# Zero-padded attention keys, a later sine and cosine, and a new deal of the modulation loads in a two-block transformer kernel

## The chip, the core and the metric

The kernel runs on one core of a Trainium2 chip. The metric is the device time of one execution in microseconds (us); lower is better.

## What is computed

The input x has 256 tokens of 2,048 channels. The first block runs two layers, which the kernel's text calls l = 0 and l = 1:

```python
h = rmsnorm(x, norm_g[l])
proj = einsum('bsd,de->bse', h, w_in[l])      # split into 12 parts
ya = swa_attention(...)    # sliding window, 8 heads, 2 key heads of width 128
yb = mla_attention(...)    # 4 heads: a part of width 128 and a rotary part of width 64
yc = diff_attention(...)   # 4 heads, two components of width 64 each: a0 - lam * a1
y = concat(ya * silu(a_g), yb * silu(b_g), yc * silu(c_g))
x = x + einsum('bse,ed->bsd', y, w_out[l])
```

Two of its score products contract over 64 channels only: MLA's rotary part (`einsum('bqhd,bkd->bhqk', qr, k_r)`) and both components of the diff attention (`einsum('bqhcd,bkhcd->bhcqk', qb, k)`). The second block has an attention and delta-rule mixer and a mixture of experts. It first scales and shifts its input by a modulation vector, the product of silu(c) with a matrix `ada_w_2` of 96 MB.

## The kernel before

**Units and pieces.** Each layer of the first block is 16 units: 12 of the input projection (512 columns each, in the order 5, 6, 11, 7, ...) and 4 of the output projection. Unit numbers below are places in this order. Unit 2 is the narrow one (192 columns, `REST`, 4 pieces), the others have 8 pieces. For a piece ScalarE rounds the weights (L2561, `w_hi`), GpSimd takes the remainder (L2252, `w_lo`), and TensorE multiplies with both (L2329 `by_hi`, L2340 `by_lo`). Steps of the attention (transposes L2297, scores L2386, L2389 and L2391, products) are set between the pieces of later units by a table. Behind unit 2, TensorE runs MLA's projections (L2297, then L2423), for which VectorE must have normed two parts of the projection (`mla_norm`: L2809, L2853).

**The ring and its queue.** Weights come in halves of 2 MB into slots 0 to 2 of a ring of four. Slot 3 is cut into two places of 1 MB for `ada_w_2`: load h goes to place h % 2, and its issue waits until load h - 2 has been used. SyncE issues everything in one list, `HALVES.order`: a half of a unit, the late loads of the unit before, the unit's other half, its first loads.

**Modulation.** VectorE uses a load in four multiply-and-sum instructions (L2988, `mods`). `ADA_LOADS[l][u]` says how many loads belong to each unit, and they stand in VectorE's own program among the attention steps; `mla_norm(l)` stands behind the loads of units 0 and 1. The column sums of later units' loads lie in banks that TensorE needs, so a unit from the seventh on begins with a wait for VectorE:

```python
def bank_free():
    v = sums(u)
    if u >= 7:
        pe.wait_ge(ada_used, ADA_FIRST[l][u])
```

**The seam of the blocks.** When the loads are all used, VectorE makes scale and shift columns of the sums (L2962, L2964). SyncE waits for them (`mod_cols`), issues thirteen small constants, and then the first two halves of the second block's first projection. VectorE adds the residual of each quarter of x (`add_x`, L3024); ScalarE takes its squares (L2674, L2677); from these comes the second block's norm (L1084 to L1090), then TensorE's scaled transposes (L380) and the first piece (L394). ScalarE, VectorE and TensorE each run their instructions in the order written.

## Time and profile before

| | before |
|---|---|
| time, median of 3 runs | 2343.66 us (2342.98 to 2345.35) |
| the profiled execution: its time, its span | 2343.04 us, 2341.3 us |
| mean granted TensorE clock | 0.983 of full |
| TensorE busy | 2210.2 us, 94% |
| VectorE, ScalarE, GpSimd busy | 930.6, 854.1, 958.3 us |
| bytes moved, mean rate | 718.65 MB, 307 GB/s |
| first block, by its rows | from 0 to about 887 us |

The span runs from the first instruction to the last of one profiled execution; its own time is 1.7 us more. A clock of 1.00 in a stretch is the level of 2.4 GHz.

### The profile page before, as it was taken

To read this page: it belongs to the slowest core of one execution; us is meant where nothing else is said; L and a number is where in the kernel's file an instruction comes from. 1 tells how busy PE (TensorE), PEld (TensorE's weight loads), DVE (VectorE), ACT (ScalarE), POOL (GpSimd) and SP (SyncE) were. 2 spreads that over 40 slices of the span, in tenths; PEclk is the share of its full clock that TensorE was granted. 3 is DMA by queue.
4 is the path that set the end of the run, shared out by engine and by line. 5 is a ranking of instruction groups with operands and counts; after the bars stand their busy time and mean duration, and the time that the engine had idled before them with its cause. 6 is when DMAs were issued, how large, how long until landed. Compare 5 with 4: busy or idle time off the path is not lost.

```text
span 2341.3 us, 31074 instructions
## 1 busy us (share of the span) xinstructions
PE 2210.2 (94%) x11961; PEld 1473.9 (63%) x11961; DVE 930.6 (40%) x2033; ACT 854.1 (36%) x1621; POOL 958.3 (41%) x763
## 2 busy tenths in 40 slices
PE   6999999999999997999999989999999999999996
PEld 5678788877877876878777764444444444444442
DVE  5565654456554484263437431222222222222223
ACT  4344555534555543443436531211111112121111
POOL 5577777977677696975544730000000000000000
PEclk9999999999999998999999989999999999999998
DMA  7877556878855674442324369999999999999995
GB/s 299 326 310 303 231 207 258 346 318 344 328 227 223 230 278 165 170 152 80 133 85 180 129 293 423 428 428 427 428 429 428 429 429 428 428 429 429 428 428 245
DMA packets 64589, 718.65 MB, mean 307 GB/s; under 512 B 7648, under 2 KB 8288, under 8 KB 14816
## 3 DMA queue, kind: packets, MB, share of 16 engines
q1 hardware_dynamic: 62688, 714.32, 74.6%
q10 hardware_dynamic: 1792, 2.84, 0.3%
q8 instruction: 73, 1.20, 0.2%
q14 instruction: 36, 0.29, 0.0%
HBM read 712.91 MB, written 4.22 MB: 306 GB/s over the span
## 4 chain that ended last, share of the span: by engine, by line
issue 41%; PE 16%; DVE 2%; POOL 1%; ACT 1%; DMA 1%; DVEq 0%; POOLq 0%; ACTq 0%
PE bank L394 5%; PE bank L448 2%; PE bank L404 2%; PE bank L458 1%; POOL weight_ring_parts L2252 1%; DMA weight_ring<-in_w_in_dram 1%; PE bank L545 0%; PE bank L654 0%; PE bank L553 0%; PE bank L550 0%; PE bank L497 0%; PE bank L499 0%; PE bank L380 0%; PE bank L490 0%; ACT w_hi_parts L2561 0%
## 5 line engine op out<-in xcount | busy, mean ns | idle before, releaser
L2252 POOL TENSOR_TENSOR weight_ring_parts<-weight_ring,w_hi_parts 128x512 fp32r<-128x512 f32 (+2 forms) x736 | 931.4, 1301 | 372.6 <-ACT w_hi_parts L2561 370.1
L2561 ACT ACTIVATE w_hi_parts<-weight_ring 128x1024 fp32r<-128x1024 f32 (+2 forms) x368 | 377.7, 1042 | 389.3 <-PE bank L2340 189.3
L1559 POOL TENSOR_TENSOR rms_out<-rms_in,minus_half 128x2 f32<-128x2 f32 x2 | 1.4, 697 | 963.7 <-DVE rms_in L1905 950.7
L2988 DVE SCALAR_TENSOR_TENSOR weight_ring<-weight_ring,bank 128x512 f32<-128x512 f32 x384 | 241.4, 683 | 82.5 <-DMA weight_ring<-in_ada_w_dram 81.6
L1642 PE MATMUL bank<-weight_ring,qk_t 128*64 128x512 f32 x1024 | 229.2, 603 | 15.7 <-DMA weight_ring<-in_expert_w_up_dram 15.7
L2329 PE MATMUL bank<-w_hi_parts,h_t_parts 128*128 128x512 f32 (+1 forms) x768 | 214.1, 403 | 12.2 <-ACT w_hi_parts L2561 12.1
L2329 PE MATMUL bank<-w_hi_parts,x_res_parts 128*128 128x512 f32 (+1 forms) x768 | 200.9, 386 | 0.0
L2340 PE MATMUL bank<-weight_ring_parts,h_t_parts 128*128 128x512 f32 (+1 forms) x768 | 194.1, 381 | 0.0
L1642 PEld LDWEIGHTS bank<-weight_ring,qk_t 128*64 128x64 f32 x1024 | 77.3, 139 | 164.7 <-issue 164.7
L2329 PEld LDWEIGHTS bank<-w_hi_parts,h_t_parts 128*128 128x128 f32 x768 | 134.8, 191 | 42.3 <-issue 15.2
L2329 PEld LDWEIGHTS bank<-w_hi_parts,x_res_parts 128*128 128x128 f32 x768 | 142.1, 191 | 30.1
L2340 PEld LDWEIGHTS bank<-weight_ring_parts,h_t_parts 128*128 128x128 f32 x768 | 140.7, 189 | 28.9
L1883 DVE TENSOR_TENSOR dist<-dist_masked,bank 128x512 f32<-128x512 f32 x16 | 11.0, 688 | 351.9 <-PE bank L1642 351.9
L1868 DVE SCALAR_TENSOR_TENSOR qk_t<-bank,slot_gate,proj 128x512 f32<-128x512 f32 x64 | 48.1, 751 | 241.0 <-PE bank L1673 241.0
L1739 ACT ACTIVATE p_t<-bank 128x512 f32<-128x512 f32 x16 | 9.6, 597 | 345.1 <-PE bank L1655 345.1
L1642 PE MATMUL bank<-w_hi,qk_t 128*64 128x512 f32 x256 | 115.9, 607 | 11.9 <-DMA h_t<-in_expert_w_up_dram 11.9
L1591 PE MATMUL bank<-p_buf,y 128*128 128x128 f32 x1024 | 122.5, 279 | 4.2 <-ACT qk_t L1718 3.1
L1591 PEld LDWEIGHTS bank<-p_buf,y 128*128 128x128 f32 x1024 | 118.2, 194 | 7.2 <-ACT qk_t L1718 5.9
L1642 PE MATMUL bank<-h_t,qk_t 128*64 128x512 f32 x256 | 116.1, 607 | 0.0
L1642 PE MATMUL bank<-proj,qk_t 128*64 128x512 f32 x512 | 112.7, 593 | 1.4 <-DMA proj<-in_expert_w_up_dram 1.4
L1673 PE MATMUL bank<-weight_ring,p_t 128*64 128x512 f32 x512 | 113.0, 594 | 0.8 <-ACT p_t L1739 0.8
L1718 ACT ACTIVATE qk_t<-bank,conv_w_t 128x128 f32<-128x128 f32 x256 | 94.5, 456 | 18.7 <-PE bank L1591 18.7
(482 smaller groups left out, 3341.1 us busy)
## 6 DMA issues: line engine op xcount, KB each, us to landing
weight_ring<-in_w_in_dram SPq DMA_DIRECT2D x64, 2048.0 KB, 8.7
weight_ring<-in_ada_w_dram SPq DMA_DIRECT2D x96, 1024.0 KB, 7.6
weight_ring<-in_expert_w_gate_dram SPq DMA_DIRECT2D x32, 2048.0 KB, 26.9
weight_ring<-in_expert_w_up_dram SPq DMA_DIRECT2D x32, 2048.0 KB, 18.2
weight_ring<-in_expert_w_down_dram SPq DMA_DIRECT2D x32, 2048.0 KB, 23.9
weight_ring<-in_w_out_dram SPq DMA_DIRECT2D x24, 2048.0 KB, 8.9
proj<-in_expert_w_gate_dram SPq DMA_DIRECT2D x16, 2048.0 KB, 26.8
proj<-in_expert_w_up_dram SPq DMA_DIRECT2D x16, 2048.0 KB, 16.1
```

The source lines that it names most:

```text
L394: mm(bank[2 * (v % 2) + t][:, 0:width], part[:, k, t * P:(t + 1) * P], w[:, n, :], start=first and part is hi and n == 0, stop=False)
L404: last = mm(bank[2 * (v % 2) + t][:, 0:width], hi[:, k, t * P:(t + 1) * P], w[:, n, :], start=False, stop=end and n == len(ks) - 1)
L1591: last = mm(ps[:, i * P:(i + 1) * P], H[:, t, k * P:(k + 1) * P], m.gm[:, t, :], start=t == 0, stop=t == TT - 1)
L1642: last = mm(bank[side][s, :], m.xg[:, 8 * j + k, s], weights(hu + e, 8)[:, k, :], start=j == 0 and k == 0, stop=j == 1 and k == 7)
L1673: last = mm(bank[4 + n % 2][s, :], m.hidt[:, f, s], weights(hu + e, 4)[:, f, c * U:(c + 1) * U], start=f == 0, stop=f == 3)
L1718: last = A_(m.xg[:, k, :], bank[2 + (tx.n - 1) % 2][:, i * P:(i + 1) * P], ACT.Identity, scale=m.gsc2[:, k:k + 1], bias=m.shc2[:, k:k + 1])
L1868: V.scalar_tensor_tensor(m.ye[:, c], bank[4 + n % 2][:, :], m.slot_gate[:, :], m.g2[:, c], ALU.mult, ALU.mult).then_inc(m.dn_copied, 1)
L2252: last = nc.gpsimd.tensor_tensor(weights(split, True)[:, at], weights(split, False)[:, at], rounded(split)[:, at].bitcast(f32), ALU.subtract)
L2329: nc.tensor.matmul(bank[2 * (v % 2) + t][:, 0:width], part(k, t), w[:, n, :], start=first and part is hi and n == 0, stop=False)
L2340: last = nc.tensor.matmul(bank[2 * (v % 2) + t][:, 0:width], hi(k, t), w[:, n, :], start=False, stop=end and n == len(ks) - 1)
L2561: A_(rounded(split), weights(split, False), ACT.Copy).then_inc(w_hi_ready, 1)
L2988: ins = V.scalar_tensor_tensor(w, w, 1.0, c_sums, ALU.mult, ALU.mult, accum_out=mod_parts[:, ph % 4, at:at + 1])
```

## The change

It has four parts. (1) Keys of width 64 are stored in tiles of 128 rows whose other 64 rows are zero: MLA's rotary key twice (`KEY_M`), the diff keys once for each component (`KEYS_D`). The scores then contract over 128 rows, and the queries are read whole. VectorE clears the other rows, and the copies out of PSUM are made in two halves. (2) ScalarE computes sine and cosine behind the copy of the first unit's sums rather than ahead of the first unit's last pieces. (3) `ADA_LOADS` is dealt anew (50 loads in layer 0, 46 in layer 1, before 48 and 48), and the opening's order is written out in `ADA_OPENING`. (4) The second block's first weight halves go to slots 2 and 0, and they are issued ahead of `mod_cols` and of the constants.

```diff
-ADA_LOADS = ((4,) * 7 + (2,) * 5 + (0, 4, 4, 2), (4,) * 7 + (2,) * 5 + (0, 4, 4, 2))
+ADA_LOADS = ((2, 5, 3, 5, 5, 5, 5) + (2,) * 5 + (0, 4, 4, 2), (4, 4, 3, 4, 5, 4, 4) + (2,) * 5 + (0, 4, 4, 0))
+ADA_OPENING = ((), ((0,), (1,)), ((2, 3, 4),), ((5, 6, 7), (8, 9, 10)))
...
+KEY_M = (15, 4)
+KEYS_D = (4, 8)
+ROWS = (slice(0, 64), slice(64, 128))
...
-                self.order += mine if l + s == 0 else mine[0:1] + late + mine[1:2]
+                if l == 0 and s < len(ADA_OPENING):
+                    for key, loads in zip(mine, ADA_OPENING[s] or ((), ())):
+                        self.order += [key] + [("a", h) for h in loads]
+                    late = [("a", h) for h in range(ADA_OPENING[s][-1][-1] + 1, ADA_FIRST[0][s + 1])] if s else []
+                    continue
+                self.order += mine[0:1] + late + mine[1:2]
...
-                self.take(("w2", p, j), j, ("piece", Q2 + 8 * p + 4 * j + 4), count, user)
+                self.take(("w2", p, j), (1 - j if p + j else 2), ("piece", Q2 + 8 * p + 4 * j + 4), count, user)
...
+    sp.dma_start(m.fn_late, a["final_norm"][D // 2:D].rearrange("(a n) -> a n", a=1).partition_broadcast(P)).then_inc(m.fn_in, 16)
...
+    for j in (0, 1):
+        half(("w2", 0, j), w[ORDER2[0], j], U)
     sp.wait_ge(m.mod_cols, 2)
-    sp.dma_start(m.fn_late, a["final_norm"][D // 2:D].rearrange("(a n) -> a n", a=1).partition_broadcast(P)).then_inc(m.fn_in, 16)
...
+        if p == 0:
+            continue
...
                 tok = slice(t * P, (t + 1) * P)
                 if kind == "M":
-                    q = slice(64 * (h % 2), 64 * (h % 2) + 64)
-                    parts = (QK[:, 5 + h, tok], QK[:, 9 + h, :]), (QK[q, 13 + h // 2, tok], QK[q, 15, :])
-                    for n, (x, y) in enumerate(parts[::-1] if t else parts):
+                    parts = (QK[:, 5 + h, tok], QK[:, 9 + h, :]), (QK[:, 13 + h // 2, tok], QK[:, KEY_M[h % 2], :])
+                    for n, (x, y) in enumerate(parts):
                         last = nc.tensor.matmul(out, x, y, start=n == 0, stop=n == 1)
                 elif kind == "D":
-                    q = slice(64 * comp, 64 * comp + 64)
-                    last = nc.tensor.matmul(out, QK[q, h, tok], QK[q, 4 + h, :], start=True, stop=True)
+                    last = nc.tensor.matmul(out, QK[:, h, tok], QK[:, KEYS_D[comp] + h, :], start=True, stop=True)
...
         def mla_norm(l):
...
+            act.wait_ge(angles_ready, 2)
...
-                for i, dst in ((0, QK[:, 0:2, :]), (2, QK[:, 4:6, :])):
-                    to(i)
-                    copy(dst, psTA[:, :])
+                to(0)
+                copy(QK[:, 0:2, :], psTA[:, :])
+                to(2)
+                act.wait_ge(ta_ready, ta.next())
+                for c, r in enumerate(ROWS):
+                    last = A_(QK[r, KEYS_D[c]:KEYS_D[c] + 2, :], psTA[r, :], ACT.Copy)
+                last.then_inc(ta_copied, 1)
...
-                act.wait_ge(angles_ready, 1)
-                A_(sinT[:, :, :], dist[:, 0, 0:64].rearrange("p (t n) -> p t n", t=TT), ACT.Sin).then_inc(setup_a, 1)
...
+                if l + p == 0:
+                    act.wait_ge(angles_ready, 1)
+                    A_(sinT[:, :, :], dist[:, 0, 0:64].rearrange("p (t n) -> p t n", t=TT), ACT.Sin).then_inc(setup_a, 1)
...
+            for c in (0, 1):
+                V.memset(QK[ROWS[1 - c], KEY_M[c], :], 0.0)
...
-                copy(QK[:, 15, :], psTD[:, 0:S])
+                dve.wait_ge(td_ready, tdr.next())
+                for c, r in enumerate(ROWS):
+                    last = V.tensor_copy(QK[r, KEY_M[c], :], psTD[r, 0:S])
+                last.then_inc(td_copied, 1)
+                td_c.next()
...
             elif kind == "prep_d":
                 copy(QK[:, 2:4, :], psTD[:, :])
+                for c in (0, 1):
+                    V.memset(QK[ROWS[1 - c], KEYS_D[c]:KEYS_D[c] + 4, :], 0.0)
                 after(l, u, kind, arg, 0)
-                copy(QK[:, 6:8, :], psTD[:, :])
+                dve.wait_ge(td_ready, tdr.next())
+                for c, r in enumerate(ROWS):
+                    last = V.tensor_copy(QK[r, KEYS_D[c] + 2:KEYS_D[c] + 4, :], psTD[r, :])
+                last.then_inc(td_copied, 1)
+                td_c.next()
...
-                link(V.tensor_tensor(distm[:, :, :], distm[:, :, :], dist[:, :, :], ALU.add))
+                V.tensor_tensor(distm[:, :, :], distm[:, :, :], dist[:, :, :], ALU.add).then_inc(angles_ready, 1)
+                dve.wait_ge(angles_ready, 2)
```

On SyncE, the first rows of the list behind the loads of x, before (`in_w_in` are weight halves of units 0 and 1, `in_w_in_rest` the narrow unit, `in_ada_w` the modulation loads):

```order
L2174 DMA weight_ring<-in_w_in_dram 128x4096 x2
L2203 DMA weight_ring<-in_ada_w_dram 128x2048
L2183 DMA ada_sums<-c_silu_scratch 128x512
L2183 DMA ada_part<-c_silu_scratch 128x512
L2203 DMA weight_ring<-in_ada_w_dram 128x2048
L2189 DMA y<-in_mla_w_uq_dram 128x3x768
L2190 DMA qk_t<-in_mla_w_ukv_dram 128x2x1024
L2174 DMA weight_ring<-in_w_in_dram 128x4096
L2203 DMA weight_ring<-in_ada_w_dram 128x2048 x2
L2174 DMA weight_ring<-in_w_in_dram 128x4096
L2203 DMA weight_ring<-in_ada_w_dram 128x2048 x2
L2174 DMA weight_ring<-in_w_in_rest_dram 128x3072
```

and of the change:

```order
L2188 DMA weight_ring<-in_w_in_dram 128x4096 x3
L2217 DMA weight_ring<-in_ada_w_dram 128x2048
L2197 DMA ada_sums<-c_silu_scratch 128x512
L2197 DMA ada_part<-c_silu_scratch 128x512
L2188 DMA weight_ring<-in_w_in_dram 128x4096
L2217 DMA weight_ring<-in_ada_w_dram 128x2048
L2203 DMA y<-in_mla_w_uq_dram 128x3x768
L2204 DMA qk_t<-in_mla_w_ukv_dram 128x2x1024
L2188 DMA weight_ring<-in_w_in_rest_dram 128x3072
L2217 DMA weight_ring<-in_ada_w_dram 128x2048 x3
L2188 DMA weight_ring<-in_w_in_dram 128x4096
L2217 DMA weight_ring<-in_ada_w_dram 128x2048 x3
```

Both halves of unit 1 now stand ahead of the second modulation load, and the narrow unit's ahead of the third.

On VectorE, in layer 0 at units 5 and 6, before (`weight_ring` rows are the modulation instructions, `row_rec` and `proj` rows finish MLA's heads, `qk_t` rows copy diff queries and keys):

```order
L2936 RECIPROCAL row_rec<-row_sum 128x2
L2941 SCALAR_TENSOR_TENSOR proj<-bank,row_rec,proj 128x128 x2
L2982 COPY bank<-ada_sums 128x512
L2988 SCALAR_TENSOR_TENSOR weight_ring,router_w<-weight_ring,bank 128x512 x3
L2936 RECIPROCAL row_rec<-row_sum 128x2
L2941 SCALAR_TENSOR_TENSOR proj<-bank,row_rec,proj 128x128 x2
L2988 SCALAR_TENSOR_TENSOR weight_ring,router_w<-weight_ring,bank 128x512 x5
L2797 COPY qk_t<-bank 128x512
L2988 SCALAR_TENSOR_TENSOR weight_ring,router_w<-weight_ring,bank 128x512 x6
L2797 COPY qk_t<-bank 128x512
L2988 SCALAR_TENSOR_TENSOR weight_ring,router_w<-weight_ring,bank 128x512 x2
```

and of the change:

```order
L3018 SCALAR_TENSOR_TENSOR weight_ring,router_w<-weight_ring,bank 128x512 x4
L2966 RECIPROCAL row_rec<-row_sum 128x2
L2971 SCALAR_TENSOR_TENSOR proj<-bank,row_rec,proj 128x128 x2
L3012 COPY bank<-ada_sums 128x512
L3018 SCALAR_TENSOR_TENSOR weight_ring,router_w<-weight_ring,bank 128x512 x3
L2966 RECIPROCAL row_rec<-row_sum 128x2
L2971 SCALAR_TENSOR_TENSOR proj<-bank,row_rec,proj 128x128 x2
L3018 SCALAR_TENSOR_TENSOR weight_ring,router_w<-weight_ring,bank 128x512 x5
L2815 COPY qk_t<-bank 128x512
L2908 MEMSET qk_t 64x1024 x2
L3018 SCALAR_TENSOR_TENSOR weight_ring,router_w<-weight_ring,bank 128x512 x6
L2912 COPY qk_t<-bank 64x512 x2
```

The copy of the keys becomes two of 64 rows, two clearings of 64 by 1,024 come ahead, and the list holds more modulation rows.

On VectorE, at the end of layer 1, before (`x_res<-x_res,bank` are the residual sums `add_x`):

```order
L2988 SCALAR_TENSOR_TENSOR weight_ring,router_w<-weight_ring,bank 128x512 x8
L3007 TENSOR_TENSOR proj<-x_res,h_t 128x512 x2
L3014 SCALAR_TENSOR_TENSOR proj,sum_sq_x<-proj 128x512 x2
L3024 TENSOR_TENSOR x_res<-x_res,bank 128x512 x2
L2988 SCALAR_TENSOR_TENSOR weight_ring,router_w<-weight_ring,bank 128x512 x8
L2962 TENSOR_REDUCE router_w<-router_w 128x48
L2964 TENSOR_TENSOR conv_w_t<-router_w,small_all 128x16 x2
L2964 TENSOR_TENSOR delta_squares<-router_w,small_all 128x16
L3007 TENSOR_TENSOR proj<-x_res,p_buf 128x512 x2
L3014 SCALAR_TENSOR_TENSOR proj,sum_sq_x<-proj 128x512 x2
```

and of the change:

```order
L3018 SCALAR_TENSOR_TENSOR weight_ring,router_w<-weight_ring,bank 128x512 x8
L2992 TENSOR_REDUCE router_w<-router_w 128x48
L2994 TENSOR_TENSOR conv_w_t<-router_w,small_all 128x16 x2
L2994 TENSOR_TENSOR delta_squares<-router_w,small_all 128x16
L3037 TENSOR_TENSOR proj<-x_res,h_t 128x512 x2
L3044 SCALAR_TENSOR_TENSOR proj,sum_sq_x<-proj 128x512 x2
L3054 TENSOR_TENSOR x_res<-x_res,bank 128x512 x2
L3037 TENSOR_TENSOR proj<-x_res,p_buf 128x512 x2
L3044 SCALAR_TENSOR_TENSOR proj,sum_sq_x<-proj 128x512 x2
```

The reduction and the columns made of it stand ahead of `add_x` of the third quarter now, and eight modulation rows behind it are gone.

## Rows read from the trace of the kernel before

**Rows 1.** The page, part 1: busy time, share of the span, instructions.

```profile
PE 2210.2 (94%) x11961; PEld 1473.9 (63%) x11961; DVE 930.6 (40%) x2033; ACT 854.1 (36%) x1621; POOL 958.3 (41%) x763
```

**Rows 2.** Timeline of the opening: start, length, engine, row, [idle before, what ended it].

```profile
38.94 0.26 ACT L2698 ACTIVATE sin_t<-dist 128x64 f32<-128x64 f32 x1 [8.71 <-DVE dist L2793]
...
39.35 1.28 ACT L2706 ACT_TABLE_LOAD   x1
...
41.94 1.99 PE L2329 MATMUL bank<-w_hi_parts,h_t_parts 128*128 128x512 f32 x4 [4.77 <-ACT w_hi_parts L2561]
...
46.29 0.69 DVE L2988 SCALAR_TENSOR_TENSOR weight_ring<-weight_ring,bank 128x512 f32<-128x512 f32 x1
...
50.24 1.25 ACT L2598 ACTIVATE proj<-bank,rms_out 128x512 f32<-128x512 f32 x2
```

**Rows 3.** Timeline of TensorE, units 1 and 2 of layer 0.

```profile
62.35 1.98 PE L2329 MATMUL bank<-w_hi_parts,h_t_parts 128*128 128x512 f32 x4 [2.23 <-ACT w_hi_parts L2561]
...
75.90 1.03 PE L2329 MATMUL bank<-w_hi_parts,h_t_parts 128*128 128x192 f32 x8
...
86.59 0.60 PE L2297 MATMUL bank<-cst,proj 128*128 128x128 f32 x4
```

**Rows 4.** Timeline of VectorE around the MLA norm of layer 0.

```profile
78.40 0.68 DVE L2988 SCALAR_TENSOR_TENSOR weight_ring<-weight_ring,bank 128x512 f32<-128x512 f32 x1
...
81.06 0.24 DVE L2809 TENSOR_SCALAR rms_in<-sum_sq 128x2 f32<-128x2 f32 x2 [1.97 <-ACT rope_q L2608]
...
82.44 2.77 DVE L2853 TENSOR_SCALAR proj<-proj,rms_out 128x384 f32<-128x384 f32 x4 [1.14 <-POOL rms_out L2241]
```

**Rows 5.** Timeline of TensorE around scores: diff (L2389), sliding window (L2391), MLA (L2386).

```profile
223.58 1.07 PE L2340 MATMUL bank<-weight_ring_parts,h_t_parts 128*128 128x512 f32 x4
224.57 1.13 PE L2389 MATMUL bank<-qk_t 64*128 64x256 f32 x4
...
226.66 1.07 PE L2329 MATMUL bank<-w_hi_parts,x_res_parts 128*128 128x512 f32 x4
...
309.65 1.07 PE L2340 MATMUL bank<-weight_ring_parts,h_t_parts 128*128 128x512 f32 x4
310.56 1.02 PE L2391 MATMUL bank<-qk_t 128*128 128x256 f32 x4
...
312.36 1.08 PE L2329 MATMUL bank<-w_hi_parts,x_res_parts 128*128 128x512 f32 x4
...
158.48 1.07 PE L2340 MATMUL bank<-weight_ring_parts,h_t_parts 128*128 128x512 f32 x4
...
162.44 1.09 PE L2329 MATMUL bank<-w_hi_parts,x_res_parts 128*128 128x512 f32 x4
```

**Rows 6.** Table by window, core 0: busy time, clock, DMA share, GB/s.

```profile
132.00:166.00 34.00, 34.00 (x159) 27.12 (x158) 16.55 (x49) 15.72 (x23) 26.37 (x22) 1.00 1.02 428
```

**Rows 7.** Timeline of SyncE, VectorE, TensorE at the start of unit 7.

```profile
199.25 0.33 SPq L2203 DMA_DIRECT2D weight_ring<-in_ada_w_dram  x1
...
209.51 0.68 DVE L2988 SCALAR_TENSOR_TENSOR weight_ring<-weight_ring,bank 128x512 f32<-128x512 f32 x1
...
211.76 1.07 PE L2329 MATMUL bank<-w_hi_parts,h_t_parts 128*128 128x512 f32 x4
```

**Rows 8.** Timeline of the end of the first block, by engine.

```profile
870.97 0.50 DVE L2962 TENSOR_REDUCE router_w<-router_w 128x48 f32<-128x192 f32 x1
...
872.32 1.27 DVE L2964 TENSOR_TENSOR delta_squares<-router_w,small_all 128x16 f32<-128x16 f32 x1
...
889.68 2.95 ACT L2561 ACTIVATE w_hi_parts<-weight_ring 128x1024 fp32r<-128x1024 f32 x3 [14.34 <-DMA weight_ring<-in_w_in_dram]
...
868.53 1.16 PE L2329 MATMUL bank<-w_hi_parts,y_parts 128*128 128x512 f32 x4 [1.69 <-ACT w_hi_parts L2561]
...
885.21 2.07 PE L2340 MATMUL bank<-weight_ring_parts,y_parts 128*128 128x512 f32 x4 [2.16 <-POOL weight_ring_parts L2252]
...
896.93 3.36 PE L380 MATMUL bank<-p_t,proj 128*128 128x128 f32 x14 [9.65 <-DVE p_t L1090]
```

14 lines of the change are left out of this document (7 added, 7 removed).

## The prediction

> **What bounds the kernel now.** I read the page first. TensorE is busy for 94% of the span [rows 1], so a gain must come from TensorE's own work or from the few places where it stands still. Next I read TensorE's timeline of the first block for rows with an idle time in brackets. The change touches three places: the opening (waits of 4.77 and 2.23 us [rows 2, 3]), the start of units 7 and later, where no wait shows [rows 7], and the seam of the blocks (waits of 1.69, 2.16 and 9.65 us [rows 8]). Behind a wait the clock is low for a while: the first four matmuls after 4.77 us take 1.99 us, against the 1.07 us of other groups, and the next four do the same. I count that as 2 x 0.9, about 1.7 us for each wait that is removed or added [rows 2, 5]. Behind the seam no part of the change acts, and I count the rest as it is. Last I read the scores, where TensorE isn't idle and yet loses time [rows 5].
>
> **Opening, ahead of unit 2.** ScalarE waits for VectorE's angles before sine at 38.94, then loads its table and rounds; TensorE waits 4.77 us for that rounding [rows 2]. Behind the sums of unit 0 the wait is gone: 4.77 + 1.7 = 6.5 us. The second wait, 2.23 us at 62.35, is for the rounding of a weight half that came late; in the new queue that half stands ahead of the second modulation load: 2.23 + 1.7 = 3.9 us. Together TensorE is 10.4 us earlier at the end of the narrow unit, at 76.2 in place of 86.59 [rows 3].
>
> **Opening, behind unit 2.** TensorE can't keep this. VectorE's first modulation instruction comes 6.94 us after the end of cosine (39.35 to 46.29), since distances and lambda stand between. Now cosine ends later: unit 0's copies end at 51.49, less 6.5 is 45.0, plus a table load of 1.28 and 0.5 for the two functions gives 46.8 [rows 2]. So the first modulation instruction comes at 53.7, 7.4 us later. Ahead of the norm stand seven loads in place of eight. Bounds for their end: seven loads of four instructions of 0.68 with no wait give 53.7 + 19.0 = 72.7; the pace of before (46.29 to 79.08 for eight, 4.1 each [rows 2, 4]) gives 82.4. The waits for loads stay, because load h is issued only after h - 2 is used, but one half less stands between them: I take 80.7, nearer the pace of before. From the norm's first row to its last is 4.15 us (81.06 to 85.21 [rows 4]); its wait of 1.97 for ScalarE's squares goes, since these now come early. TensorE resumes at 84.85 in place of 86.59: 1.7 us, less some low clock behind a wait that is now 8.6 us. **I take a gain of 1.3**, between 0 (82.4 + 4.15 = 86.55) and 10.4 (72.7 + 4.15 = 76.9).
>
> **Padded keys.** From the last ordinary group ahead to the second behind, diff scores take 226.66 - 223.58 = 3.08 us. Sliding-window scores, which have 128 rows and as many matmuls, take 1.80 from their start (310.56 to 312.36), and 0.91 for the group ahead, 2.71. The MLA scores with twice the matmuls take 162.44 - 158.48 = 3.96 [rows 5]. A window matmul costs (1.80 - 0.91)/4 = 0.22, so MLA without a change of shape would be 0.91 + 8 x 0.22 + 0.91 = 3.6. There are 16 groups of diff scores and 8 of MLA: 16 x 0.37 + 8 x 0.36 = **8.8 us gained**. Bounds: nothing, if the loss belongs to something else, and 10. On VectorE it adds two clearings of 64 x 1024 for each layer (at most two 512-column instructions of 0.68 each, 2.7 us for both [rows 2]), small ones for MLA, and one more copy of at most 0.7. VectorE is busy 16.55 of 34 us in this stretch [rows 6], which hides them unless it is behind in its modulation, below.
>
> The Trainium skill speaks on both sides here. "TensorEngine Tiling (Array Packing)", Key Properties, says that changing the tiling mode drains TensorE; that agrees with the 0.37. "TensorE: Matmul & The Clock Gate", Why this matters for your kernels, says that matmuls of few rows placed in distinct row groups run at the same time, which would speak against padding: with two of four diff matmuls hidden the old form would be 0.44 us cheaper than 128 rows, and padding would cost 16 x 0.44 = 7. The trace disagrees: the old form is 0.37 dearer, and the matmuls of one diff group all read the same 64 rows.
>
> **Layer 0's modulation.** Units 3 to 6 now carry 5 loads each, and unit 7 begins only when 30 have been used, not 28. Before, the last needed instruction ends at 210.19 and unit 7 starts at 211.76 without a wait: 1.6 us of slack [rows 7]. Two more loads fall due. The last load before was issued at 199.25 and used up by 210.19, 10.9 us with two under way, 5.5 each; but that is also what four in a unit of 21.8 us ask for (eight pieces of three groups of 0.91 [rows 5]), so it doesn't show what the queue can do. The opening's 4.1 each would bring five in 20.5 us and cost nothing; 5.5 each would be 5.6 late for each unit and soon over 8. Nearer the opening's pace, I put the last use at about 213 where TensorE, some 1.3 us ahead from the opening and up to 2.9 from MLA's scores, would be ready at 208 to 210.5: a wait of 2.5 to 5. VectorE and the loads have part of that lead too, so I take the lower end, 2.3, and 1.7 of clock. Between 132 and 166 the DMA engines have a share of 1.02 at 428 GB/s [rows 6]: a fifth load there delays something by 1 MB/428 GB/s = 2.45 us, most of it inside VectorE's idle time. MLA's scores and outputs, which stand behind these rows on VectorE, may wait below 1 us. **I take a loss of 4**, bounds 0 and 8. In layer 1 the first seven units carry 28 as before, and unit 15 has none; I charge nothing.
>
> **The seam.** ScalarE waits 14.34 us for the first weight half of the second block, which stands behind the constants, and rounds it until 892.6; only then come its squares, VectorE's norm and TensorE at 896.93 [rows 8]. With the halves first, the rounding is done before TensorE's last matmuls end at 887.28. VectorE's residual sum (about 1.3) puts the squares at 888.6 in place of 892.6, 4.0 earlier, of which VectorE's own share of the squares leaves **3.7 gained**. Against that, the columns (870.97 to 873.59, 2.6 us [rows 8]) now stand ahead of VectorE's third residual sum. ScalarE's squares and roundings are queued behind this sum; the wait of 1.69 at 868.53 becomes 4.3, and as GpSimd sets the pace at the block's end (2.16 at 885.21), this isn't made good: **2.6 lost**. Net 1.1. The thirteen constants come about 1 us later, and their readers are many microseconds away.
>
> **Sum.** 1.3 + 8.8 - 4 + 1.1 = 7.2. The profiled execution took 2343.04 us (span 2341.3), so 2335.8; the median of the runs, 2343.66, is 0.6 higher, and I say 2336. A measurement of this kernel tells about 0.2%, 4.7 us.
>
> **The rivals.** (a) The opening's gain comes through whole: the modulation loads run without waits, TensorE resumes at 76.9. For it: the queue has no weight half to bring between 60 and 75 besides unit 3's. Against: VectorE's waits for loads before. It adds 8.4: 2328. (b) Padding gives nothing, and the 0.37 belongs to the change of source and columns: 2345.2. Against: window scores have the same change of source and don't show it. (c) The slower one: modulation in layer 0. Four loads more than four per unit, in a stretch with the DMA engines full, delay weights or modulation by 2.45 each, 9.8 in all; with five waits at 1.7 of clock and the 2.3 at unit 7 this is 20.6 in place of 4, and gives 2353. It decides against the change once the stalls of units 3 to 7 exceed 4 + 7.2 = 11.2 us. Against it: VectorE is half idle even where the DMA engines are full [rows 6], and the queue brought a load each 4.1 us in the opening beside as many weights. (d) The change of columns at the seam and the layer-0 waits both come at their upper end (8 in place of 4, no net gain in place of 1.1): 2341, within 0.2%.
>
> **Chances.** Forecast 0.57, its own range 2332 to 2340; (a) 0.13; (b) 0.11; (c) 0.09; (d) 0.10. The range 2326 to 2344 leaves out (c), most of (b) and a part of (a). Faster by over 0.2% (below 2339): 0.54 of the forecast, 0.13 of (a), 0.03 of (b), together 0.70. Slower (above 2348.4): (c), 0.09, and 0.01 of (b). Within: the rest, 0.20.
>
> **What would show it.** TensorE: no row with a wait near 41.94 and 62; the narrow unit from about 65.5 to 76; then a wait of 8 to 9 us, the first L2297 transposes near 85. Scores of every kind with 128 rows, 2.7 us from group to group around diff scores. A wait of about 2 us at the first row of unit 7 in layer 0. At the seam, a wait of about 4.3 in place of 1.69 in unit 15, and about 6 in place of 9.65 ahead of L380. It would be wrong if score groups still took 3.08, if the wait behind the narrow unit were missing or over 11 us, or if layer 0 had waits in units 3 to 6.

## The result, and where the time went

The changed kernel is slower. Its median is 2351.96 us (17 runs, 2347.24 to 2358.62) where the kernel before takes 2345.06 us beside it (17 runs, 2341.56 to 2348.25): ratio 1.0028, 95% interval 1.0020 to 1.0036. I had forecast 2336, 7.7 below the median that I knew then, with a range up to 2344. The profiled execution took 2352.25 us, its span is 2349.6, 8.3 more than before. TensorE is busy for about as long as before (the page, part 1; it answers to [rows 1]):

```profile
PE 2206.1 (94%) x11961; PEld 1482.2 (63%) x11961; DVE 944.3 (40%) x2047; ACT 856.6 (36%) x1624; POOL 957.2 (41%) x763
```

Since TensorE's instructions stand in the same order in both kernels, the same instruction can be looked up in both traces. The table gives its start (us from the span's start); the last two columns are what each stretch, from the row above to this row, takes more or less than before. Line numbers are those of the kernel before.

| what starts there | before | changed | stretch | difference |
|---|---|---|---|---|
| narrow unit | 75.90 | 65.74 | from 0 | -10.2 |
| second part of MLA's projection (L2423) | 101.65 | 106.67 | opening, behind it | +15.2 |
| first piece of unit 8, layer 0 | 241.61 | 256.20 | units 3 to 7, layer 0 | +9.6 |
| second unit of layer 1, first pieces | 479.76 | 493.65 | rest of layer 0, unit 0 of layer 1 | -0.7 |
| second part of MLA's projection, layer 1 | 529.48 | 539.58 | units 1 and 2, layer 1 | -3.8 |
| a piece late in layer 1's attention | 706.32 | 711.87 | attention of layer 1 | -4.6 |
| scaled transposes, second block (L380) | 896.93 | 900.63 | seam | -1.9 |
| the experts' router (L779) | 1379.99 | 1389.19 | mixer of the second block | +5.5 |
| one of the last matmuls | 2328.37 | 2336.99 | experts | -0.6 |

**The opening.** First VectorE, ScalarE and GpSimd around sine, from the timeline of the changed kernel, then VectorE's last modulation row ahead of the norm, the norm, and TensorE. They answer to [rows 2 to 4].

```profile
44.24 1.25 ACT L2610 ACTIVATE proj<-bank,rms_out 128x512 f32<-128x512 f32 x2
...
46.80 0.26 ACT L2731 ACTIVATE sin_t<-dist 128x64 f32<-128x64 f32 x1
...
44.04 1.25 DVE L2810 TENSOR_TENSOR p_buf<-p_buf 128x64 f32<-128x64 f32 x1
...
47.23 1.93 DVE L3081 TENSOR_SCALAR dist<-p_buf,pos_col 128x256 f32<-128x256 f32 x2 [0.72 <-ACT cos_t L2732]
...
41.42 18.76 POOL L2266 TENSOR_TENSOR weight_ring_parts<-weight_ring,w_hi_parts 128x512 fp32r<-128x512 f32 x14
...
58.33 0.69 DVE L3018 SCALAR_TENSOR_TENSOR weight_ring<-weight_ring,bank 128x512 f32<-128x512 f32 x1
...
84.85 0.68 DVE L3018 SCALAR_TENSOR_TENSOR weight_ring<-weight_ring,bank 128x512 f32<-128x512 f32 x1
...
86.83 4.76 DVE L2871 TENSOR_SCALAR proj<-proj,rms_out 128x384 f32<-128x384 f32 x4 [1.13 <-POOL rms_out L2255]
...
86.76 8.40 POOL L2266 TENSOR_TENSOR weight_ring_parts<-weight_ring,w_hi_parts 128x384 fp32r<-128x384 f32 x7
...
88.88 2.02 PE L2354 MATMUL bank<-weight_ring_parts,h_t_parts 128*128 128x192 f32 x8 [13.17 <-POOL weight_ring_parts L2266]
...
91.65 0.69 PE L2311 MATMUL bank<-cst,proj 128*128 128x128 f32 x2 [0.75 <-DVE proj L2871]
```

The same stretch before: GpSimd ahead of and behind its pause, the same angle instruction inside the pause, one of the lambda instructions behind it, and GpSimd beside the norm.

```profile
29.45 7.68 POOL L2252 TENSOR_TENSOR weight_ring_parts<-weight_ring,w_hi_parts 128x512 fp32r<-128x512 f32 x6
41.88 15.05 POOL L2252 TENSOR_TENSOR weight_ring_parts<-weight_ring,w_hi_parts 128x512 fp32r<-128x512 f32 x12 [4.75 <-ACT w_hi_parts L2561]
...
38.45 0.22 DVE L2792 TENSOR_TENSOR p_buf<-p_buf 128x64 f32<-128x64 f32 x1
...
43.21 1.20 DVE L3059 TENSOR_TENSOR lam<-lam,small_all 128x1 f32<-128x1 f32 x1
...
82.37 2.10 POOL L2252 TENSOR_TENSOR weight_ring_parts<-weight_ring,w_hi_parts 128x384 fp32r<-128x384 f32 x2
```

GpSimd now works from 30 to 70 us without a pause. One angle instruction of VectorE (44.04, L2810) takes 1.25 us; before, in GpSimd's pause (37.1 to 41.9), it took 0.22. Distances and lambda take 11.1 us from the end of cosine (47.20) to the first modulation row (58.33), and not 6.94 [rows 2]. Seven loads are used by 85.53, 3.9 us each. The norm's four multiplications take 4.76 us, not 2.77 [rows 4]: GpSimd's remainders now run beside all of them, where before two stood beside their start. TensorE stands still for 13.17 us inside the narrow unit, because GpSimd has its root for the norm ahead of the last remainders, and it starts the transposes at 91.65 in place of 86.59 [rows 3].

**Units 4 to 7 of layer 0.** ScalarE's wait for weights, SyncE's queue, and TensorE's waits, from the timelines of the changed kernel; they answer to [rows 7].

```profile
148.53 2.01 ACT L2573 ACTIVATE w_hi_parts<-weight_ring 128x1024 fp32r<-128x1024 f32 x2 [9.95 <-DMA weight_ring<-in_w_in_dram]
...
140.62 4.25 SPq L2217 DMA_DIRECT2D weight_ring<-in_ada_w_dram  x2
...
144.91 0.43 SPq L2188 DMA_DIRECT2D weight_ring<-in_w_in_dram  x1
...
149.64 1.20 PE L2343 MATMUL bank<-w_hi_parts,h_t_parts 128*128 128x512 f32 x4 [2.19 <-ACT w_hi_parts L2573]
...
178.66 1.99 PE L2399 MATMUL bank<-qk_t 128*128 128x256 f32 x8 [1.44 <-DVE p_buf L2924]
...
224.30 0.68 DVE L3018 SCALAR_TENSOR_TENSOR weight_ring<-weight_ring,bank 128x512 f32<-128x512 f32 x1
...
225.04 2.07 PE L2343 MATMUL bank<-w_hi_parts,h_t_parts 128*128 128x512 f32 x4 [4.33 <-DVE weight_ring L3018]
```

SyncE waits from 140.62 to 144.87 for a place for modulation loads, and a weight half stands behind them in the same queue: ScalarE gets a half only at 148.53, after 9.95 us, and TensorE waits 2.19 us in the middle of unit 4. MLA's scores, in unit 5, wait twice for VectorE (0.99 at 172.48, 1.44 at 178.66). Unit 7 waits 4.33 us for the thirtieth load, which is used up at 224.98; its first four matmuls take 2.07 us, against 1.07 elsewhere, and the granted clock is 0.50 from 225 to 229. These four waits are 8.95 us; the trace of before shows none in these units.

**Scores.** One group of diff scores in the changed kernel (L2401), as in [rows 5]:

```profile
239.46 1.07 PE L2354 MATMUL bank<-weight_ring_parts,h_t_parts 128*128 128x512 f32 x4
240.37 1.02 PE L2401 MATMUL bank<-qk_t 128*128 128x256 f32 x4
...
242.17 1.08 PE L2343 MATMUL bank<-w_hi_parts,x_res_parts 128*128 128x512 f32 x4
```

From group to group 242.17 - 239.46 = 2.71 us, where it took 3.08. The forecast was 2.7.

**The seam.** The columns and the third residual sum on VectorE, ScalarE behind it, TensorE, and a wait in the second block. They answer to [rows 8].

```profile
867.85 1.32 DVE L2994 TENSOR_TENSOR delta_squares<-router_w,small_all 128x16 f32<-128x16 f32 x1
...
873.88 1.28 DVE L3054 TENSOR_TENSOR x_res<-x_res,bank 128x512 f32<-128x512 f32 x2
...
875.20 0.63 ACT L2691 ACTIVATE proj<-x_res 128x512 f32<-128x512 f32 x1 [9.25 <-DVE x_res L3054]
...
877.62 2.04 PE L2343 MATMUL bank<-w_hi_parts,y_parts 128*128 128x512 f32 x4 [4.62 <-ACT w_hi_parts L2573]
...
900.63 1.65 PE L394 MATMUL bank<-p_t,proj 128*128 128x128 f32 x6 [6.06 <-DVE p_t L1104]
...
1260.41 0.94 PE L668 MATMUL bank<-y,qk_t 128*128 128x128 f32 x6 [2.66 <-ACT p_t L841]
```

The wait behind the columns is 4.62 us (forecast 4.3), the wait ahead of the scaled transposes 6.06 (forecast 6). At 1260.41 stands a wait of 2.66 us that was 0.23 before. I had no step for that one. The columns' price at the block's end is small: the waits for GpSimd that stood there before (0.33 at 881.85, 2.16 at 885.21) are gone.

### The profile page after: what moved, and what is told of

It is laid out like the page before. It is cut to its first block, busy times and chain, and to the rows that moved or that the text cites. A ratio compares the mean times of both kernels' runs of the same rounds, so it can differ in the third digit from the quotient of the medians.

```text
span 2349.6 us, 31096 instructions
## 1 busy us (share of the span) xinstructions
PE 2206.1 (94%) x11961; PEld 1482.2 (63%) x11961; DVE 944.3 (40%) x2047; ACT 856.6 (36%) x1624; POOL 957.2 (41%) x763
## 4 chain that ended last, share of the span: by engine, by line
issue 41%; PE 17%; DVE 1%; DMA 1%; ACT 1%; DVEq 0%; POOLq 0%; POOL 0%; ACTq 0%
PE bank L408 6%; PE bank L418 3%; PE bank L462 2%; PE bank L472 1%; DMA weight_ring<-in_w_in_dram 1%; PE bank L559 0%; PE bank L668 0%; PE bank L567 0%; DMA weight_ring<-in_w_out_dram 0%; PE bank L564 0%; ACT w_hi_parts L2573 0%; PE bank L511 0%; PE bank L513 0%; PE bank L394 0%; PE bank L504 0%
## 5 line engine op out<-in xcount | busy, mean ns | idle before, releaser
L2343 PE MATMUL bank<-w_hi_parts,h_t_parts 128*128 128x512 f32 (+1 forms) x768 | 215.1, 404 | 11.2 <-ACT w_hi_parts L2573 6.9
L2354 PE MATMUL bank<-weight_ring_parts,h_t_parts 128*128 128x512 f32 (+1 forms) x768 | 194.7, 382 | 13.2 <-POOL weight_ring_parts L2266 13.2
```

What stands on the lines that cost most here:

```text
L2343: nc.tensor.matmul(bank[2 * (v % 2) + t][:, 0:width], part(k, t), w[:, n, :], start=first and part is hi and n == 0, stop=False)
L2354: last = nc.tensor.matmul(bank[2 * (v % 2) + t][:, 0:width], hi(k, t), w[:, n, :], start=False, stop=end and n == len(ks) - 1)
```

## The experiments

All times are medians; changes in us that stand behind a ratio are that ratio's, and can differ from the difference of the medians by a microsecond or two. Each ratio is that of the kernel to the kernel before, run beside it on the same chip, with its 95% interval. Figures by stretch are those of one profiled execution each. "The matmul at 101.65" is the one that starts there before.

### e1: padded keys alone

Edit: the parts of the diff for `KEY_M`, `KEYS_D`, the scores, the clearings and the copies in halves, of which these stand for all:

```diff
-                    last = nc.tensor.matmul(out, QK[q, h, tok], QK[q, 4 + h, :], start=True, stop=True)
+                    last = nc.tensor.matmul(out, QK[:, h, tok], QK[:, KEYS_D[comp] + h, :], start=True, stop=True)
...
+                    V.memset(QK[ROWS[1 - c], KEYS_D[c]:KEYS_D[c] + 4, :], 0.0)
```

> The kernel before with the padded keys alone. Theory P (what the trace of the changed kernel suggests): each of 16 diff and 8 MLA score groups saves 0.37 to 0.42 us, VectorE's clearings (0.91 us each) and the split copies hide, so about 9 us faster: 2336, ratio 0.996. Rival Q: the clearings and the second copies cost waits of their own in layer 0, where the row of modulation is already tight (unit 7), and the gain is under 4 us.

Measured: 2338.59 us, ratio 0.9959 (0.9946 to 0.9972): 9.6 us faster by the ratio, 8.0 by the medians. By the trace the stretch 101.65 to 241.61 is 3.0 us shorter and the attention of layer 1 (529.48 to 706.32) 4.5 us: 12 groups of scores stand in the latter, 0.38 each. The first block's gain up to 706.32 is 9.5. No wait appeared for the clearings, as theory P had it. At the seam TensorE now waits longer:

```profile
890.02 2.29 PE L383 MATMUL bank<-p_t,proj 128*128 128x128 f32 x9 [13.43 <-DVE p_t L1093]
```

9.65 became 13.43 us. SyncE issues the second block's first weights at 873.50, 6.5 us sooner than before (880.03), but TensorE is done with the first block 10.7 us sooner (876.59, 887.28): the difference comes back as a longer wait. The profiled execution, the slowest of the five, has a span only 2.5 us shorter than that of the kernel before.

### e2: sine and cosine alone

```diff
-                act.wait_ge(angles_ready, 1)
-                A_(sinT[:, :, :], dist[:, 0, 0:64]...
...
+                if l + p == 0:
+                    act.wait_ge(angles_ready, 1)
+                    A_(sinT[:, :, :], dist[:, 0, 0:64]...
```

> The kernel before with sine and cosine behind the first unit's sums alone; loads and queue as before. Theory P (VectorE's small instructions are four to six times as long while GpSimd works beside them, so what used to run in GpSimd's pause now takes 11 us and not 7): VectorE's first modulation row near 58, the norm held to about 95 by eight loads, TensorE's first piece with remainders of the narrow unit waits some 15 us, and the kernel is 7 to 12 us slower, 2351 to 2356. Rival Q: the late norm is the work of the new load queue, and sine alone gains the 6.5 us of the wait it removes or loses none: 2337 to 2344.

Measured: 2355.29 us, ratio 1.0034 (1.0022 to 1.0047): 8 us slower, at the low end of the theory's 7 to 12. The place was another. SyncE, ScalarE and TensorE in unit 1:

```profile
57.89 2.76 SPq L2203 DMA_DIRECT2D weight_ring<-in_ada_w_dram  x2
...
60.70 0.43 SPq L2174 DMA_DIRECT2D weight_ring<-in_w_in_dram  x1
...
71.34 2.95 ACT L2561 ACTIVATE w_hi_parts<-weight_ring 128x1024 fp32r<-128x1024 f32 x3 [22.34 <-DMA weight_ring<-in_w_in_dram]
...
72.45 2.08 PE L2329 MATMUL bank<-w_hi_parts,h_t_parts 128*128 128x512 f32 x4 [18.39 <-ACT w_hi_parts L2561]
```

With the queue of before, the second half of unit 1 stands behind loads 2 and 3, and load 3 is issued only when VectorE has used load 1. VectorE's first modulation row is late (55.35 in place of 46.29), so the half is issued at 60.70, not 51.64, and TensorE waits 18.39 us in unit 1, before it ever comes to the norm. At the matmul at 101.65 this kernel is 9.1 us behind.

### e3b: the deal and the opening's order alone

ScalarE's squares of the norm wait for the distances here, as in the change.

```diff
-ADA_LOADS = ((4,) * 7 + (2,) * 5 + (0, 4, 4, 2), (4,) * 7 + (2,) * 5 + (0, 4, 4, 2))
+ADA_LOADS = ((2, 5, 3, 5, 5, 5, 5) + (2,) * 5 + (0, 4, 4, 2), (4, 4, 3, 4, 5, 4, 4) + (2,) * 5 + (0, 4, 4, 0))
+ADA_OPENING = ((), ((0,), (1,)), ((2, 3, 4),), ((5, 6, 7), (8, 9, 10)))
...
+            act.wait_ge(angles_ready, 2)
```

> The kernel before with the new deal of modulation loads and the written opening; sine stays ahead, and ScalarE's squares of the norm wait for VectorE's distances as in the change. Theory P: VectorE starts its modulation near 46, seven loads end before 78, the wait of 2.23 us in unit 1 goes, TensorE's first transposes come some 4 us sooner than before; then units 5 to 7 of layer 0 lose about 8, layer 1's second unit gains 4, and the columns ahead of the third residual sum lose 3 at the seam: 2345 to 2350, ratio 1.000 to 1.003. Rival Q: units 5 to 7 stall only because the opening was late in the changed kernel; the deal alone is 4 to 8 us faster.

Measured: 2349.38 us, ratio 1.0011 (1.0002 to 1.0019), in the theory's range. The matmul at 101.65 starts at 102.95, no sooner than before; that part of the theory (4 us sooner) failed. Units 3 to 7 of layer 0 take 8.6 us more, with waits of 1.47, 1.01 and 3.55 us, so they stall without a late sine. The stretch from 479.76 to 529.48 takes 5.1 less (the wait of 2.60 us in unit 1 of layer 1 is 0.67). The seam takes 3.1 less, where the theory had 3 more: the wait behind the columns is there (4.63 us), but the waits for GpSimd at the block's end are gone, and the wait ahead of L380 is 6.41 us in place of 9.65.

### e4: the new seam alone

```diff
-                self.take(("w2", p, j), j, ...
+                self.take(("w2", p, j), (1 - j if p + j else 2), ...
...
+    for j in (0, 1):
+        half(("w2", 0, j), w[ORDER2[0], j], U)
     sp.wait_ge(m.mod_cols, 2)
```

> The kernel before with the second block's first weights ahead of its constants, columns of the modulation where they were. Theory P: the wait of 14.34 us of ScalarE goes, TensorE's wait ahead of L380 falls from 9.65 to 6, and no wait grows in unit 15: 3.7 us faster, 2341. Rival Q: the second block loses behind it what is gained (it took 4.6 us longer in the changed kernel from the first piece to the end), and the time is that of before or up to 1 us more.

Measured: 2343.27 us, ratio 0.9983 (0.9974 to 0.9992), about 4 us faster, as theory P had it (3.7). The wait ahead of L380 is 6.06 us. The seam (706.32 to 896.93) is 4.4 us shorter; the mixer of the second block 3.3 longer, with 2.5 of it between 1026.70 and 1252.29. Of these 3.3, 1.7 to 2.2 stand in the traces of e1, e2 and e3b too, which leave that stretch as it was.

### e5: GpSimd's root behind the narrow unit's remainders

```diff
-            split_to(q + FIRST[NARROW] + AHEAD)
+            split_to(q + FIRST[NARROW + 1] - 1)
             root(2, 6)
```

> The changed kernel with GpSimd's root for the MLA norm moved behind the last remainder of the narrow unit (it stood ahead of it). Theory P: the last group of remainders no longer waits for VectorE's modulation; TensorE's wait of 13.17 us becomes one of 10 to 11 ahead of the transposes, GpSimd is idle while VectorE norms, whose four instructions fall from 4.76 to about 2.8 us, and the transposes start at 88 to 90 in place of 91.65: 2 to 3 us faster than the changed kernel, 2349. Rival Q: the order on GpSimd costs the whole difference between 84.85 (forecast) and 91.65: 6 to 7 us faster, 2345.

Measured: 2353.43 us, ratio 1.0028 (1.0018 to 1.0038), the same as the changed kernel. Both expectations failed. TensorE's wait moved and grew; VectorE's norm didn't get faster, since GpSimd goes on with unit 3's remainders at once:

```profile
92.85 1.12 PE L2311 MATMUL bank<-cst,proj 128*128 128x128 f32 x4 [16.01 <-DVE proj L2871]
...
87.51 5.28 DVE L2871 TENSOR_SCALAR proj<-proj,rms_out 128x384 f32<-128x384 f32 x4 [1.13 <-POOL rms_out L2255]
...
87.45 7.69 POOL L2266 TENSOR_TENSOR weight_ring_parts<-weight_ring,w_hi_parts 128x512 fp32r<-128x512 f32 x6
```

The transposes start at 92.85, where theory P had 88 to 90. So the wait of 13.17 us was only where TensorE stood while the norm was late, not a cause.

### e6: the changed kernel with sine and cosine back in their old place

```diff
                 split_to(q + 5)
+                act.wait_ge(angles_ready, 1)
+                A_(sinT[:, :, :], dist[:, 0, 0:64]...
...
-                if l + p == 0:
-                    act.wait_ge(angles_ready, 1)
-                    A_(sinT[:, :, :], dist[:, 0, 0:64]...
```

> The changed kernel with sine and cosine back ahead of the first unit's last pieces. Theory P: VectorE's angles and distances fall into GpSimd's pause again, its first modulation row comes near 46 in place of 58, the transposes at 82 to 84 in place of 91.65, 8 to 9 us sooner although TensorE waits 4.8 for sine again; the stalls of units 5 to 7 shrink by at most 3. Together 2338 to 2343, 9 to 13 faster than the changed kernel. Rival Q: the late norm is the load queue's work and not sine's: the transposes stay within 3 us of 91.65, and the time above 2348.

Measured: 2347.87 us, ratio 1.0003 (0.9992 to 1.0013), 4 to 6 us faster than the changed kernel, where the theory had 9 to 13. VectorE's first modulation row is at 46.60, as the theory said, yet the transposes start at 87.18, not at 82 to 84: 4.5 of the 8 or 9 us. Units 3 to 7 still take 10.0 us more than before (102.93 to 252.87), although the opening is nearly that of before. What stands in the way in the opening is the load behind the narrow unit's half:

```profile
59.87 0.69 DVE L3017 SCALAR_TENSOR_TENSOR weight_ring<-weight_ring,bank 128x512 f32<-128x512 f32 x1 [8.31 <-DMA weight_ring<-in_ada_w_dram]
```

VectorE is ready for load 2 at 51.5 and gets it at 59.87, and the seven loads end at 81.08, not 11.7 but 4.5 us before the changed kernel's. The norm takes 4.76 us here too.

This kernel is e3b with padded keys and the new seam added. The two are worth 13.8 us on the kernel before (e7, below), but only 2 us on e3b (1.0011 against 1.0003).

### e7: padded keys and the new seam together

The edits of e1 and e4 on the kernel before:

```diff
+KEY_M = (15, 4)
+KEYS_D = (4, 8)
...
+                self.take(("w2", p, j), (1 - j if p + j else 2), ...
```

> The kernel before with padded keys and with the second block's first weights ahead of its constants; sine, loads and their queue as before. Theory P: the two gains add, 9 at the end of the first block, and at the seam 3.8 plus the 2.9 that the keys alone lost there, behind which the second block gives back about 2: 2332 to 2335 where before is 2346, ratio 0.994 to 0.996. Rival Q: what the first block saves is lost again in the expert phase, which the DMA engines bound, and the ratio is above 0.997.

Measured: 2334.15 us, ratio 0.9941 (0.9928 to 0.9954), 14 us faster than before, as theory P had it. The gains add.

### e8: that, and five loads in units 3 to 6 of layer 0

```diff
+ADA_LOADS = ((4, 4, 4, 5, 5, 5, 5) + (2,) * 5 + (0, 4, 4, 2), (4, 3, 3, 3, 4, 3, 4) + (2,) * 5 + (0, 4, 4, 2))
```

> The kernel of padded keys and seam, with one thing more: five modulation loads in units 3 to 6 of layer 0 in place of four (layer 1 has four fewer, spread over its first seven units). The opening is that of the kernel before. Theory P: the fifth load stands in the one queue ahead of weight halves and in VectorE's list ahead of MLA's scores, so units 5 to 7 of layer 0 stall as in the changed kernel (late weights 2.3, scores 1 to 2.5, unit 7 4.5 and its low clock 2.6): 8 to 10 slower than padded keys and seam alone, 2342 to 2344. Rival Q: the stalls come from the late opening; without it five loads fit, and the time is within 2 us of 2334.

Measured: 2349.96 us, ratio 1.0011 (1.0000 to 1.0023): some 16 us slower than e7, where the theory had 8 to 10. TensorE at unit 7 and, later, near the end of layer 0:

```profile
223.38 1.87 PE L2337 MATMUL bank<-w_hi_parts,h_t_parts 128*128 128x512 f32 x4 [4.13 <-DVE weight_ring L3010]
...
437.24 1.35 PE L2305 MATMUL bank<-cst,x_res 128*128 128x128 f32 x8 [2.70 <-DVE x_res_parts L2838]
```

The stretch 101.65 to 241.61 takes 150.2 us, against 136.9 in e7, with the opening unchanged: 13.2 us. So the stalls don't need a late opening. This deal isn't quite that of the change: unit 7 waits for 32 loads, where the change has 30 and the kernel before 28. E3b and e6 have the change's own deal with an opening near that of before, and stall as well. Another 4.4 come in the rest of layer 0, where a wait of 2.70 for VectorE is new; VectorE makes columns of the modulation just ahead of it (432.15 to 436.3). That one neither theory had, and it isn't tested further.

### e9b: e7 with the opening's order of the queue

```diff
+ADA_OPENING = ((), ((0,), (1,)), ((2, 3, 4, 5, 6, 7),), ((8, 9, 10, 11), (12, 13)))
```

> The kernel of padded keys and seam, with one thing more: both halves of unit 1 ahead of the second modulation load and the narrow unit's half ahead of the third; four loads for each unit, sine where it was (ScalarE's squares wait for the distances as in the change). Theory P: TensorE's wait of 2.2 to 3.4 us in unit 1 goes and its low clock with it, but VectorE's eight loads end where they did or later, so the transposes behind the narrow unit gain nothing: within 2 us of 2334. Rival Q: the 3.9 to 5 us come through to the transposes: 2329 to 2331.

Measured: 2332.74 us, ratio 0.9947 (0.9935 to 0.9960), the same as e7. TensorE begins the narrow unit 5.8 us before e7 (73.25, 79.03) and loses 4.0 of it by the matmul at 101.65, since loads 2 to 7 now stand behind the narrow unit's half, which itself waits for a free slot:

```profile
51.69 0.34 SPq L2188 DMA_DIRECT2D weight_ring<-in_w_in_rest_dram  x1
52.07 22.76 SPq L2217 DMA_DIRECT2D weight_ring<-in_ada_w_dram  x6
...
60.68 0.69 DVE L3017 SCALAR_TENSOR_TENSOR weight_ring<-weight_ring,bank 128x512 f32<-128x512 f32 x1 [8.53 <-DMA weight_ring<-in_ada_w_dram]
```

VectorE, ready at 52, waits 8.53 us for load 2. The same wait is 8.45 us in e3b and 8.31 in e6. In the changed kernel it is 2.56, since VectorE comes there only at 63.3. E7's own opening, with the code of before, is 3.1 us later at the narrow unit than in the trace of before (79.03, 75.90), so of the 5.8 us only 2.7 stand against before.

### e12: e7 with the slots of the output weights turned

```diff
-            self.take(("o2", h), h % RING, ...
+            self.take(("o2", h), (1, 0, 2, 3)[h % RING], ...
```

> The kernel of padded keys and seam, with one thing more: the second block's output weights take slots 1, 0, 2, 3 in turn in place of 0, 1, 2, 3, so the first of them takes the slot that the swapped halves free first. Theory P: with the swap, the first output half was issued some 14 us late and ScalarE waits for it, which costs the 2.2 us that every kernel with the new seam loses near its 1250th microsecond; this goes: 2 us faster, 2332. Rival Q: the loss belongs to something else at the seam and stays.

Measured: 2331.31 us, ratio 0.9933 (0.9921 to 0.9946). First e7, SyncE's first output weights and ScalarE; then the same two in e12:

```profile
1233.68 1.93 SPq L311 DMA_DIRECT2D weight_ring<-in_w_out_dram  x4
...
1241.53 1.06 ACT L2567 ACTIVATE w_hi_parts<-weight_ring 128x1024 fp32r<-128x1024 f32 x1 [2.01 <-DMA weight_ring<-in_w_out_dram]
```

```profile
1218.61 0.33 SPq L311 DMA_DIRECT2D weight_ring<-in_w_out_dram  x1
...
1239.12 1.05 ACT L2567 ACTIVATE w_hi_parts<-weight_ring 128x1024 fp32r<-128x1024 f32 x1
```

The first output half is issued 15 us sooner and ScalarE's wait of 2.01 is gone; the mixer of the second block is 2.2 us shorter. TensorE's wait in front of the piece at 1252.29 is 1.84 us in e7, and 0.23 in e12 as before. That the run as a whole is faster than e7, by 2.8 us by the medians and 1.9 by the ratios, agrees, but the intervals of the two overlap.

### e13: the gains in one kernel

The edits of e7, e9b and e12:

```diff
+ADA_OPENING = ((), ((0,), (1,)), ((2, 3, 4, 5, 6, 7),), ((8, 9, 10, 11), (12, 13)))
...
+            self.take(("o2", h), (1, 0, 2, 3)[h % RING], ...
```

> Padded keys, the new seam, the opening order of e9b and the output slots of e12 in one kernel: the pieces that gained or cost nothing, with four loads for each unit and sine ahead as before. If the gains add: the first block 1 to 3 us before that of e12, so 2329 to 2331 where before is 2346, ratio 0.992 to 0.993. If the opening's order gains nothing in time: 2331 to 2332, as e12.

Measured: 2334.45 us, ratio 0.9937 (0.9923 to 0.9952): no better than e12 or e7 within their intervals, and outside of both figures expected. TensorE's wait of e7 near 1250 is 0.23 us here too, so the turned slots do their work, but a gain of 1 to 2 us can't be told in the time. E7, e9b, e12 and e13 can't be told apart; the lowest ratio is that of e12, 0.67% below the kernel before and, by the two ratios, 0.95% below the changed one.

### e14: GpSimd all but idle in units 0 and 1

The changed kernel with this. It leaves out GpSimd's remainders of units 0 and 1 but for 16 columns, and ScalarE writes a second copy of the weights in their place, so it doesn't compute the reference:

```diff
-                width = weights(split, True).shape[-1] // 2
+                width = 16 if split < FIRST[2] else weights(split, True).shape[-1] // 2
...
+                if split < FIRST[2]:
+                    done = A_(weights(split, True), weights(split, False), ACT.Copy)
```

> The changed kernel with GpSimd all but idle in the first two units: its remainders there are left out (ScalarE writes a second copy of the weights in their place, one more instruction of 1 us for each piece, and GpSimd only 16 columns), so the output isn't the reference's. Theory P (VectorE's small instructions are slow because GpSimd works beside them): each angle instruction of 128x64 takes 0.2 us and not 1.2, distances follow at 0.3 to 0.7, and VectorE's first modulation row comes at 46 to 52 in place of 58.33. Rival Q: they are slow by themselves or because of ScalarE or the DMA traffic: still 1.2 us each, first row within 1.5 us of 58.

Measured: 2352.56 us in one execution, without an interval. VectorE's angle and distance instructions, GpSimd beside them, and the first modulation row:

```profile
35.04 0.23 DVE L2813 TENSOR_TENSOR p_buf<-p_buf 128x64 f32<-128x64 f32 x1
...
51.04 0.62 DVE L3084 TENSOR_SCALAR dist<-p_buf,pos_col 128x256 f32<-128x256 f32 x2 [15.54 <-ACT cos_t L2735]
...
43.12 0.39 POOL L2266 TENSOR_TENSOR weight_ring_parts<-w_hi_parts 128x16 fp32r<-128x16 f32 x2 [1.51 <-ACT weight_ring_parts L2575]
...
54.86 0.69 DVE L3021 SCALAR_TENSOR_TENSOR weight_ring<-weight_ring,bank 128x512 f32<-128x512 f32 x1
```

The angle instruction that took 1.25 us takes 0.23; from the distances to the first modulation row it is 3.8 us, where the changed kernel has 11.1. The rivals fall: ScalarE is busier (26.6 of the 28 us from 30 on, against 15.7 in the changed kernel), and the distances run at 0.62 us for two while the DMA engines' share is 0.79 (36 to 58), against 0.63 in the changed kernel (46 to 58). That settles why VectorE was late. The first row itself comes at 54.86, outside of the 46 to 52 I had named, because ScalarE's added copies put cosine's end at 51. The norm, where GpSimd works again, takes 4.76 us as in the changed kernel.

## Why the prediction was wrong, step by step

**Padded keys: right by themselves.** The term was 8.8 us; e1 measures 9.5 in the first block and 8.0 to 9.6 in the time, and the spacing of 2.71 is that of the forecast. That the change of shape is what costs (and not the change of source) is shown for the diff groups, since nothing else changed in them. In the changed kernel only a part of it arrives: layer 1's attention is 4.6 us shorter, as in e1, but in units 3 to 7 of layer 0 the 3.0 us that TensorE saves come back as waits: e3b, without the keys, waits 6.0 us there and takes 8.6 more than before; the changed kernel, with them, waits 8.95 and takes 9.6 more.

**The opening ahead of unit 2: right.** Forecast 10.4 us sooner at the narrow unit's end, 10.2 measured at its start.

**The opening behind unit 2: wrong.** The step was that the first modulation instruction comes 6.94 us after the end of cosine, wherever cosine stands. I moved a row's duration to a time when another engine works. Measured 11.1, and 2 us more for the norm; the first row came at 58.33 and not 53.7, the transposes at 91.65 and not 84.85. The term was +1.3, the trace has -5.0 (101.65 to 106.67). Of the 6.8 us at the transposes, 4.6 are the first row and 2.0 the norm; the pace of the seven loads was right (27.0 us forecast, 27.2 measured). The trace of before held the warning: angles and distances had their fast rows in GpSimd's pause of 4.75 us, and lambda's rows behind it took 1.2 us each. E14 shows the cause of the late first row. For the norm the cause is read from the traces alone: 2.77 us where GpSimd stopped early (before), 3.77 with a short pause (e9b), 4.76 without one (changed kernel, e6, e14). A second limit lay behind the first: with sine in its old place (e6) the first row comes at 46.60, but the new order of the queue holds load 2 back, and the seven loads still end at 81.08. My 80.7 agreed with this limit by luck. So an earlier first row gains only 4.5 us.

The Trainium skill has this as a rule: "SBUF — State Buffer", Who interferes with whom, says that a VectorE instruction in a two-port mode, or with two inputs in SBUF, and a GpSimd instruction that reads SBUF exclude each other for the whole of an instruction. The trace agrees: 1.25 us beside GpSimd's instructions of 1.3 (the mean in the page's part 5), 0.22 alone, and the modulation rows, whose second input is in PSUM, stay at 0.68 in both cases.

**Layer 0's modulation: wrong in size, and one wait was missing.** The term was -4. The changed kernel takes 9.6 us more between 101.65 and 241.61; if the keys' 3.0 (e1) are counted as gained, the loads cost 12.6. Without the padded keys they cost 8.6 (e3b), and e8, whose opening is that of before and whose deal has two loads more by unit 7, loses 13.2. The waits are 8.95 us: unit 7's (2.3 forecast, 4.33 measured), the scores' (under 1 forecast, 2.43 measured), and one of 2.19 in unit 4 that I had no term for: a modulation load that waits for its place holds the weight half behind it. The rest is mostly unit 7's low clock. It was the place of rival (c), whose price in layer 0, 20.6, was too high; the 11.2 us from which it decides were passed. That the whole, 2352, is (c)'s 2353 is luck: the opening and the mixer, less layer 1's gain, made up what its price had too much. Two of the signs of being wrong that I had named came: the wait behind the narrow unit was over 11 us (13.17), and layer 0 had waits in units 4 and 5.

**The seam: direction right, size small.** Forecast +1.1; the stretch from 706.32 to 896.93 is 1.9 shorter. The step that the columns' 2.6 us aren't made good was wrong. The wait behind them came (4.62 us), but the waits for GpSimd at the block's end, 0.33 and 2.16, went: the four waits of before are 13.8 us together, the two that are left 10.7. The constants came 12 us later (885.91, 874.04 before), not 1, since SyncE now waits for a weight slot ahead of them. The new slots cost what I had not priced at all, and against my step that nothing acts behind the seam: TensorE's wait at 1252.29 grows from 0.23 to 2.66 us, and e12 and e13, with the output slots turned, have 0.23 again. That is 2.4 of the 5.5 that the mixer takes more. Another 1.7 to 2.2 stand in the traces of e1, e2 and e3b as well, which run the mixer as it was, so they are the spread of executions. The last microsecond stays open.

**Layer 1: a gain I charged at nothing.** 3.8 us, mostly from a weight half that no longer comes late in its unit 1. E3b, with 5.1 us less there, shows that the deal of the loads and the queue's order do it; 0.8 stand in the trace of e1 too.

The sum of the table: +5.0 + 9.6 - 0.7 - 3.8 - 4.6 - 1.9 + 5.5 - 0.6 = +8.5, where the span has 8.3.

## What to carry to other kernels

Before moving a stretch of VectorE work, look at what GpSimd does at the old and at the new place: the duration of a row belongs to its neighbours too. Here one in-order DMA queue carried both a stream limited by its two places and the weights, and one load more per unit made weights late; count the issue waits, not only the bytes. When buffer slots are swapped, follow the last user of each slot into the next phase. And a bundle of edits is worth taking apart: here two parts gained 14 us by themselves, and the other two lost more than that. A gain on TensorE also needs TensorE to be what the stretch waits for: on top of the new deal of the loads the same two parts gained 2.
